# New homes for three tiles, a contiguous first load and 30 early matmuls in an encoder layer on eight cores

## The chip, the cores and the metric

One Trainium2 chip, all 8 cores, one program on each. The metric is the device time of the slowest core in microseconds (us). Every core computes its own 256 of the 2,048 tokens; nothing passes between cores.

## What is computed

One layer of a streaming encoder, in float32, on x of 2,048 tokens by 1,024 features:

```python
h = _rmsnorm(x, mix_norm[l])
z = h @ w_in[l]
u, v, q, f, i, og, gates = _split_cols(z, IN_SIZES)
a = _gmlp_branch(gelu(u), gelu(v), ...)           # blocks of 128 tokens
b = _hgrn2_branch(q, f, i, og, ...)               # gated recurrence over all tokens, state 4 x 128 x 128
y = sigmoid(gate_a) * (a @ w_br_gm[l]) + sigmoid(gate_b) * (b @ w_br_hg[l])
x = x + y @ w_out[l]
h = _rmsnorm(x, ffn_norm[l])
x = x + _conv_ffn(h, w_up[l], conv_w[l], conv_b[l], w_down[l])
return _rmsnorm(x, final_norm)
```

## The kernel before

Each core carries the recurrence from its own beginning: it walks over 8 **tiles** of 256 tokens (tile 7 is its own), and for tiles 0 to 6 computes only what the state needs, the forget gates (`f`) and the values (`i`). For its own tile it then computes all the rest.

Every float32 operand is split in an upper part (`..._hi`, written by ScalarE as fp32r) and the rest (`..._lo`, by VectorE), and each product is three matmuls: hi x hi, hi x lo, lo x hi (helper `three`, lines 1241, 1242, 1248). Weights come in **units** of 128 x 8 x 128 numbers, 512 KB, one DMA each. Units 0 to 3 (forget columns) and 4 to 7 (values) stay in SBUF as `res_hi`, `res_lo`; 112 more are streamed through `raw`, `w_hi` and `w_lo`. x lies in `x_in`, two tiles side by side, and h in `h_hi` and `h_lo` in the same way. TensorE's work in order:

- Tile 0: four forget columns (24 matmuls each of 128x256; the first in line order 1308, 1310, 1314, as its inputs arrive), the token sums (`spread_sums`, L1276), then the values of both blocks (`first_values`, L1327 and 1333, and `values`, L1354 to 1356; 24 matmuls of 128x512 for each block).
- Tiles 1 to 7: four forget columns, the state's update (L1390), the values of two blocks. In the last block the stationary operand is not `h` but a reversed copy, `back_hi` and `back_lo`.
- 28 streamed units for q, og, u and the gates (24 matmuls of 128x258 each, moving operand `h[:, k, MAIN]`), 4 for v (72 of 128x512 together, moving operand `w_hi` and `w_lo`, stationary operand `h`), then the branches, w_out (moving `y`), the up projection (moving `hu` and `h2`, 44 units), and the down projection (moving `g`, 528 matmuls of 128x256).

In a forget column h is the moving operand and the resident unit the stationary one; in the values it is the other way round. Tiles are placed by hand, one after another (`room`, `place`), so the byte at which each begins in its partition follows from the sizes. Some of these **homes**, with the remainder by 512 that the change speaks of, each row of a tile being a multiple of 512 bytes unless said:

| tile | home before | mod 512 | home after | mod 512 |
|---|---|---|---|---|
| w_hi, w_lo (streamed units) | 28,800 on | 128 | the same | 128 |
| h_hi / h_lo | 61,568 / 77,952 | 128 | 61,760 / 78,144 | 320 |
| res units 0 to 3 (forget) | 163,136 on | 320 | 163,456 on | 128 |
| res units 4 to 7 (values) | 195,904 on | 320 | 196,416 on | 320 |
| back_hi / back_lo | 154,944 / 159,040 | 320 | 155,136 / 159,232 | 0 |
| g_hi / g_lo | 163,136 / 185,664 | 320 | 164,160 / 186,688 | 320 |
| h2_hi / h2_lo (rows of 1,032 bytes) | 61,568 / 77,952 | 128 | 62,592 / 78,976 | 128 |
| y_hi (rows of 1,032 bytes) | 163,136 | 320 | 163,456 | 128 |

`h[:, k, MAIN]` begins 1,016 bytes behind the home of h, so at 120 mod 512 before and at 312 after.

The beginning: SyncE issues all loads in one queue: params, x of tile 0 in four pieces of two k each (`load_first`), unit 0 behind the first piece, units 1 to 4, ident, units 5 to 7, x of tile 1, constants. ScalarE makes `h_hi` of k 0 and 1 (`first_hi`), all of `res_hi[0]` (`split_hi(0)`), h_hi of k 2 to 7, units 1 and 2, the squares of tile 0, units 3 to 6, then the root of the token sums (`root(0)`, L456, behind `spread_sums`), and unit 7. VectorE follows with the lower parts, and behind `root(0)` (its L782) does the factors, gates and scans of tiles 0 and 1 and h of tile 2 (`lower_h`, L802). TensorE waits for `ones` (a memset), then for `hi_made` and each k.

Of the kernel before, what the change touches and what calls it, by code (L numbers as in the profile page):

```python
# [15 lines left out]
FF = 2816  # L16
KF = FF // P
# [11 lines left out]
T = SEQ // CORES  # L29
# [108 lines left out]
def build(nc, x_t, w_units, par, masks_in, ident_in, gm_wt, ln_b, gm_bs, out):  # L138
# [59 lines left out]
    at_tok = room(KD * COL)  # L198
    kd_tok = place("kd_tok", [P, NH, T], F32, at_tok)
    i_tok = place("i_tok", [P, BLK, NH * P], F32, at_tok + HEADS)  # L200
    gate_b = place("gate_b", [P, KD, W], F32, at_tok)
    at_x = room(KD * T * 4)
    h_f32 = place("h_f32", [P, KD, T], F32, at_x)
# [5 lines left out]
    sumc_hi, sumc_lo = (place(n, [P, W], F32R, at_x + i * COL) for i, n in enumerate(("sumc_hi", "sumc_lo")))  # L209


    arena = room(2 * RESIDENT * UNIT)
    res_hi = [place(f"res_hi{u}", [P, KD, P], F32R, arena + 2 * u * UNIT) for u in range(RESIDENT)]
    res_lo = [place(f"res_lo{u}", [P, KD, P], F32R, arena + (2 * u + 1) * UNIT) for u in range(RESIDENT)]
    g_hi = place("g_hi", [P, KF, T], F32R, arena)
    g_lo = place("g_lo", [P, KF, T], F32R, arena + KF * T * 4)
    fin = place("fin", [P, BLK, KD, P], F32, at_h_hi)
    h2_hi, h2_lo = place("h2_hi", [P, KD, W], F32R, at_h_hi), place("h2_lo", [P, KD, W], F32R, at_h_lo)

    OWN_W = NH * T  # L220
    HALF = OWN_W // 2
# [6 lines left out]
    k_first = {s: place(f"k_first{s}", [P, HALF], F32, at_kf + n * HALF * 4) for n, s in enumerate(LEVELS)}  # L228
    og_act = place("og_act", [P, NH, W], F32, at_kf + len(LEVELS) * HALF * 4)
    assert at_kf + len(LEVELS) * HALF * 4 + NH * COL <= arena + 2 * NH * UNIT  # L230
    at_qr = arena + 2 * NH * UNIT
    q_right = {s: place(f"q_right{s}", [P, HALF], F32, at_qr + n * HALF * 4) for n, s in enumerate(LEVELS)}
    at_qk = at_qr + len(LEVELS) * HALF * 4
    qk, scores = place("qk", [P, OWN_W], F32, at_qk), place("scores", [P, OWN_W], F32, at_qk + HEADS)
    q_act = place("q_act", [P, NH, W], F32, at_qk + 2 * HEADS)
    qp = place("qp", [P, OWN_W], F32, at_qk + 2 * HEADS + NH * COL)
    assert at_qk + 3 * HEADS + NH * COL <= arena + 2 * RESIDENT * UNIT

    a_hi, a_lo = (place(n, [P, NH, W], F32R, at_kf + i * NH * COL) for i, n in enumerate(("a_hi", "a_lo")))
    a_f32 = place("a_f32", [P, NH, W], F32, at_kf + 2 * NH * COL)  # L240
# [9 lines left out]
    hu_hi, hu_lo = place("hu_hi", [P, KD, W], F32R, at_tok), place("hu_lo", [P, KD, W], F32R, at_kf)  # L250
    z = [place(f"z{n}", [P, W], F32, at_run + n * COL) for n in range(4)]
    z += [place(f"z{n}", [P, W], F32, at_x + n * COL) for n in range(4, EARLY)]
    assert 2 * KF * T * 4 <= at_qk - arena
    assert KD * COL <= 3 * HEADS and at_qk + KD * COL <= arena + 2 * RESIDENT * UNIT

    bank = [nc.alloc_psum_tensor(f"bank{i}", [P, 512], F32) for i in range(8)]

# [1 line left out]
    def sem(name):  # L259
        return nc.alloc_semaphore(name)  # L260

    par_in, ident_here, consts_in, out_sent = sem("par_in"), sem("ident_here"), sem("consts_in"), sem("out_sent")
    x_here = [sem("x_here0"), sem("x_here1")]
    x_first = [sem(f"x_first{i}") for i in range(KD // 2)]
    hx_hi_made, hx_lo_made = sem("hx_hi_made"), sem("hx_lo_made")
    first_sig, tok_inv_made = sem("first_sig"), sem("tok_inv_made")
    first_spread, inv_copied = sem("first_spread"), sem("inv_copied")
# [57 lines left out]
    def unit_end(m):  # L325
# [16 lines left out]
            return up_done, m - U_UP + 1  # L342
        return down_done, m - U_DOWN + 1

    def tokens_of(i):

        return slice(HALO + i * P, HALO + (i + 1) * P)
# [8 lines left out]
    @block.sync  # L356
    def _(sp):
        def load_first(i):

            sp.dma_start(x_in[:, 2 * i:2 * i + 2, half(0)], x_t[0, :, 2 * i:2 * i + 2, :]).then_inc(x_first[i], 16)  # L360

        def load_x(n):

            if n >= 2:
                sp.wait_ge(hn_made, 2 * (n - 1))
            sp.dma_start(x_in[:, :, half(n)], x_t[n]).then_inc(x_here[n % 2], 16)

        def load_unit(u):

            dst, here, _ = place_of(u)  # L370
            if u >= RESIDENT:
                m = u - RESIDENT
                sp.wait_ge(lo_made, m + 1 if m < RAW else u - RAW + 1)
            sp.dma_start(dst[:, :, :], w_units[u]).then_inc(here, 16)

        sp.dma_start(params[:, :], par).then_inc(par_in, 16)
        load_first(0)
        load_unit(0)
        for i in range(1, KD // 2):
            load_first(i)  # L380
        for u in range(1, 5):
            load_unit(u)
        consts = ((ident[:, :], ident_in), (gm_w[:, :, :], gm_wt), (lnb_row[:, :], ln_b.broadcast_to([P, NH * P])),
                  (bs_row[:, :], gm_bs.broadcast_to([P, NH * P])), (masks[:, :], masks_in))
        sp.dma_start(*consts[0]).then_inc(ident_here, 16)
        for u in range(5, RESIDENT):
            load_unit(u)
        load_x(1)
        for dst, src in consts[1:]:
            sp.dma_start(dst, src).then_inc(consts_in, 16)  # L390

        tiles_before = {RESIDENT: (2,), RESIDENT + 1: (3,), RESIDENT + 4: (4,), RESIDENT + 5: (5,),
                        RESIDENT + 6: (6,), RESIDENT + 7: (7,)}
# [23 lines left out]
    def _(act):  # L417
# [16 lines left out]

        def first_hi(n, k):

            act.wait_ge(x_here[n] if n else x_first[k // 2], 16)
            act.activation(h_hi[:, k, half(n)], x_in[:, k, half(n)], ACT.Copy, scale=par_col(C_MIXN + k)).then_inc(hx_hi_made, 1)

        def square(n):  # L440
            if n:
                act.wait_ge(x_here[n % 2], 16 * ((n + 1) // 2))

                act.wait_ge(*((hlo_made, 2 * (n - RAW_TILES)) if n > RAW_TILES else (spread_done, n)))
            act.activation(h_f32[:, :, :], x_in[:, :, half(n)], ACT.Square).then_inc(sq_made, 1)

        def upper_sum(n):

# [68 lines left out]
        act.activation(lower[:, 1, :], lower[:, 0, :], ACT.Exp).then_inc(exp_made, 1)  # L517

        act.wait_ge(par_in, 16)
        first_hi(0, 0)  # L520
        first_hi(0, 1)
        split_hi(0)
        for k in range(2, KD):
            first_hi(0, k)
        split_hi(1)
        split_hi(2)
# [198 lines left out]
    def _(dve):  # L725
# [47 lines left out]

        def first_lo(n, k):
            dve.wait_ge(hx_hi_made, n * KD + k + 1)
            dve.scalar_tensor_tensor(out=h_lo[:, k, half(n)], in0=x_in[:, k, half(n)], scalar=par_col(C_MIXN + k),
                                     in1=h_hi[:, k, half(n)].bitcast(F32), op0=ALU.mult, op1=ALU.subtract).then_inc(hx_lo_made, 1)

        def first_factors(n):
# [84 lines left out]
        dve.tensor_scalar(lower[:, 3, :], lower[:, 2, :], -1.0, 1.0, ALU.mult, ALU.add).then_inc(lower_made, 1)  # L864
        dve.wait_ge(lower_made, 1)
        dve.wait_ge(zeroed, 3)
        first_lo(0, 0)
        first_lo(0, 1)
        split_lo(0)
        for k in range(2, KD):  # L870
            first_lo(0, k)
        split_lo(1)
        split_lo(2)
# [361 lines left out]
    def _(pe):  # L1235
# [61 lines left out]
        def forget_column(n, h, between=None):  # L1297
            c = col_f(n, h)
            b = c % 2 if n else FIRST_BANKS[h]
            if n:  # L1300
                bank_free(c)
            pe.wait_ge(hi_made, RES_F + h + 1)
            if n == 0 and h == 0:

                hi, lo = res_hi[RES_F], res_lo[RES_F]
                for k in range(KD):
                    pe.wait_ge(hx_hi_made, k + 1)
                    pe.matmul(bank[0][:, 0:T], hi[:, k, :], h_hi[:, k, half(0)], start=k == 0, stop=False)  # L1308
                    pe.wait_ge(hx_lo_made, k + 1)
                    pe.matmul(bank[0][:, 0:T], hi[:, k, :], h_lo[:, k, half(0)], start=False, stop=False)  # L1310
                    if k == 1:
                        pe.wait_ge(lo_made, RES_F + 1)
                    for j in range(k + 1) if k == 1 else (k,) if k else ():
                        mm = pe.matmul(bank[0][:, 0:T], lo[:, j, :], h_hi[:, j, half(0)], start=False, stop=j == KD - 1)  # L1314
                mm.then_inc(col_done, 1)
                return
            three(bank[b][:, 0:T], res_hi[RES_F + h], res_lo[RES_F + h], lambda k: h_hi[:, k, half(n)],
                  lambda k: h_lo[:, k, half(n)], range(KD), wait_lo=RES_F + h + 1,
                  ready=input_ready(n) if h == 0 else None, between=between).then_inc(col_done, 1)
# [402 lines left out]
```

## Time and profile before

| | us |
|---|---|
| median of 3 runs (575.07 to 577.12) | 576.52 |
| profiled execution, its own time | 576.25 |
| its span, core 1 (the slowest; cores 572.3 to 574.5) | 574.5 |
| time of the execution outside that span | 1.75 |
| PE busy in the span | 557.5 |
| PE's first matmul | 10.24 |
| DVE busy / ACT busy | 432.4 / 311.2 |

The span counts from the first to the last instruction of the slowest core. PE is matmuls, PEld weight loads, DVE VectorE, ACT ScalarE. Matmuls overlap, so one lasts longer than its place in the stream; what counts is the distance from one start to the next, called **spacing** below, and got from a stretch of known count.

### The profile page before, as it was taken

To read this page: it belongs to the slowest core of one execution; us is meant where nothing else is said; L and a number is where in the kernel's file an instruction comes from. 1 tells how busy PE (TensorE), PEld (TensorE's weight loads), DVE (VectorE), ACT (ScalarE), POOL (GpSimd) and SP (SyncE) were. 2 spreads that over 40 slices of the span, in tenths; PEclk is the share of its full clock that TensorE was granted. 3 is DMA by queue.
4 is the path that set the end of the run, shared out by engine and by line. 5 is a ranking of instruction groups with operands and counts; after the bars stand their busy time and mean duration, and the time that the engine had idled before them with its cause. 6 is when DMAs were issued, how large, how long until landed. Compare 5 with 4: busy or idle time off the path is not lost.

```text
span 574.5 us, 10447 instructions; the slowest of 8 cores (572.3 to 574.5 us)
## 1 busy us (share of the span) xinstructions
PE 557.5 (97%) x4240; PEld 534.4 (93%) x4240; DVE 432.4 (75%) x776; ACT 311.2 (54%) x483; POOL 1.7 (0%) x8
## 2 busy tenths in 40 slices
PE   2999999999999999999999999999999999999995
PEld 2989989898989989989999999999999999999995
DVE  3699996876959465855857978789999888886552
ACT  4785555464635114436428564656777666657541
POOL 1000000000000000000000000000000000000000
PEclk9999999999999999999999999999999999999998
DMA  7963123030300002464332565554567555557652
GB/s 198 297 193 113 36 76 94 18 111 2 111 0 2 1 1 72 139 191 148 113 111 84 180 214 165 168 184 147 180 213 214 185 187 181 184 161 225 216 148 74
DMA packets 27712, 76.61 MB, mean 133 GB/s; under 512 B 2320, under 2 KB 10768, under 8 KB 27664
## 3 DMA queue, kind: packets, MB, share of 16 engines
q1 hardware_dynamic: 27664, 75.94, 42.8%
q8 instruction: 34, 0.56, 0.4%
q14 instruction: 14, 0.11, 0.1%
HBM read 74.88 MB, written 1.05 MB: 132 GB/s over the span
## 4 chain that ended last, share of the span: by engine, by line
PE 96%; DMA 1%; DVE 1%; ACT 0%; issue 0%; DVEq 0%; SPq 0%; ACTq 0%
PE bank L1241 23%; PE bank L1242 23%; PE bank L1248 23%; PE bank L1354 5%; PE bank L1356 5%; PE bank L1355 5%; PE bank L1390 2%; DMA raw<-w_units 1%; PE bank L1464 1%; PE bank L1369 1%; PE bank L1449 1%; PE bank L1448 1%; PE bank L1450 1%; PE bank L1308 0%; PE bank L1314 0%; PE bank L1310 0%
## 5 line engine op out<-in xcount | busy, mean ns | idle before, releaser
L743 DVE TENSOR_TENSOR w_lo<-raw,w_hi 128x1024 fp32r<-128x1024 f32 x116 | 141.4, 1221 | 69.1 <-ACT w_hi L428 69.0
L428 ACT ACTIVATE w_hi<-raw 128x1024 fp32r<-128x1024 f32 x116 | 122.5, 1057 | 72.0 <-PE bank L1248 40.5
L1241 PE MATMUL bank<-h_hi,w_hi 128*128 128x258 f32 x528 | 129.3, 282 | 0.0
L1242 PE MATMUL bank<-h_lo,w_hi 128*128 128x258 f32 x528 | 128.9, 282 | 0.0
L1241 PEld LDWEIGHTS bank<-h_hi,w_hi 128*128 128x128 f32 x528 | 99.6, 189 | 0.1
L1242 PEld LDWEIGHTS bank<-h_lo,w_hi 128*128 128x128 f32 x528 | 99.6, 189 | 0.1
L1248 PE MATMUL bank<-h_hi,w_lo 128*128 128x258 f32 x528 | 74.1, 282 | 0.0
L1248 PEld LDWEIGHTS bank<-h_hi,w_lo 128*128 128x128 f32 x528 | 67.7, 189 | 0.0
L1241 PE MATMUL bank<-h_hi,res_hi 128*128 128x256 f32 x248 | 61.5, 286 | 0.0
L1242 PE MATMUL bank<-h_lo,res_hi 128*128 128x256 f32 x248 | 60.0, 280 | 0.0
L1241 PEld LDWEIGHTS bank<-h_hi,res_hi 128*128 128x128 f32 x248 | 47.0, 190 | 0.0
L1242 PEld LDWEIGHTS bank<-h_lo,res_hi 128*128 128x128 f32 x248 | 47.0, 190 | 0.0
L1354 PE MATMUL bank<-res_hi,h_hi 128*128 128x512 f32 x112 | 44.3, 395 | 0.0
L1356 PE MATMUL bank<-res_lo,h_hi 128*128 128x512 f32 x112 | 44.2, 395 | 0.0
L1355 PE MATMUL bank<-res_hi,h_lo 128*128 128x512 f32 x112 | 44.2, 394 | 0.0
L1242 PE MATMUL bank<-g_lo,w_hi 128*128 128x256 f32 x176 | 41.1, 276 | 0.0
L1241 PE MATMUL bank<-g_hi,w_hi 128*128 128x256 f32 x176 | 41.1, 276 | 0.0
L1165 DVE SCALAR_TENSOR_TENSOR conv<-bank,params,conv 128x256 f32<-128x256 f32 x78 | 37.5, 481 | 2.0 <-ACT conv L679 0.6
L1248 PE MATMUL bank<-h_hi,res_lo 128*128 128x256 f32 x248 | 34.1, 279 | 0.0
L1242 PEld LDWEIGHTS bank<-g_lo,w_hi 128*128 128x128 f32 x176 | 33.0, 188 | 0.0
L1241 PEld LDWEIGHTS bank<-g_hi,w_hi 128*128 128x128 f32 x176 | 33.0, 188 | 0.0
L1248 PEld LDWEIGHTS bank<-h_hi,res_lo 128*128 128x128 f32 x248 | 31.3, 188 | 0.0
(277 smaller groups left out, 1001.0 us busy)
## 6 DMA issues: line engine op xcount, KB each, us to landing
raw<-w_units SPq DMA_DIRECT2D x119, 512.0 KB, 4.2
x_in<-x_t SPq DMA_DIRECT2D x7, 1024.0 KB, 8.0
staged<-w_units SPq DMA_DIRECT2D x5, 512.0 KB, 11.3
x_in<-x_t SPq DMA_DIRECT2D x4, 256.0 KB, 9.2
out<-fin SPq DMA_DIRECT2D x4, 256.0 KB, 2.5
masks<-masks_in SPq DMA_DIRECT2D x1, 512.0 KB, 11.4
gm_w<-gm_wt SPq DMA_DIRECT2D x1, 256.0 KB, 15.3
lnb_row<-ln_b SPq DMA_DIRECT2D x1, 256.0 KB, 10.5
```

The lines of the kernel that those rows point to most:

```text
L428: act.activation(dst[:, :, :], src[:, :, :], ACT.Copy).then_inc(hi_made, 1)
L743: dve.tensor_tensor(lo[:, :, :], place_of(u)[0][:, :, :], hi[:, :, :].bitcast(F32), ALU.subtract).then_inc(lo_made, 1)
L1165: op = dve.scalar_tensor_tensor(out=buf[:, :], in0=up_column(n)[:, tap:T + tap], scalar=par_col(C_CW + 2 * KF * tap + f + j * KF), in1=buf ...
L1241: pe.matmul(dst, hi[:, k, :], rhs_hi(k), start=first and n == 0, stop=False)
L1242: pe.matmul(dst, hi[:, k, :], rhs_lo(k), start=False, stop=False)
L1248: mm = pe.matmul(dst, lo[:, k, :], rhs_hi(k), start=False, stop=last and n == len(ks) - 1)
L1354: pe.matmul(dst, hi, res_hi[u][:, cols, :], start=k == 0, stop=False)
L1355: pe.matmul(dst, lo, res_hi[u][:, cols, :], start=False, stop=False)
L1356: mm = pe.matmul(dst, hi, res_lo[u][:, cols, :], start=False, stop=k == KD - 1)
L1369: mm = pe.transpose(bank[4 + g][:, i * P:(i + 1) * P], keys[:, h, b * P:(b + 1) * P], ident[:, :])
L1390: mm = pe.matmul(bank[6][:, cols], kd_tok[:, h, b * P:(b + 1) * P], i_tok[:, b, cols], start=b == 0, stop=b == BLK - 1)
L1448: pe.matmul(bank[2 + c][:, :], h_hi[:, k, at], hi[:, cols, :], start=k == 0, stop=False)
```

## The change

It does five things: (1) `h` moves to 320 mod 1024, forget units to 128 mod 512, value units to 320 mod 512, with `g` and `h2` placed so that their remainders stay; (2) x of tile 0 goes to a buffer of its own, `x_early`, in which a partition's 8 KB are contiguous, by two DMAs of 512 KB in place of four of 256 KB; (3) 30 matmuls of `ones` by `ones` run on TensorE ahead of the first column, into bank 7, read by nothing; (4) unit 0 is split in two halves on ScalarE and VectorE, with semaphores of their own; (5) the first column waits for the halves.

```diff
+WARM = 30
...
+    def line_up(residue, modulus=1024):
+        top[0] += (residue - top[0]) % modulus
+
+    line_up(320)
     at_h_hi, at_h_lo = room(KD * 2 * T * 4), room(KD * 2 * T * 4)
...
+    x_early = place("x_early", [P, KD, T], F32, at_tok)
...
-    arena = room(2 * RESIDENT * UNIT)
-    res_hi = [place(f"res_hi{u}", [P, KD, P], F32R, arena + 2 * u * UNIT) for u in range(RESIDENT)]
-    res_lo = [place(f"res_lo{u}", [P, KD, P], F32R, arena + (2 * u + 1) * UNIT) for u in range(RESIDENT)]
-    g_hi = place("g_hi", [P, KF, T], F32R, arena)
-    g_lo = place("g_lo", [P, KF, T], F32R, arena + KF * T * 4)
+    line_up(128, 512)
+    arena = room(2 * NH * UNIT)
+    line_up(320, 512)
+    at_qr = room(2 * NH * UNIT)
+    at_res = [(at_qr if u >= RES_I else arena) + 2 * (u % NH) * UNIT for u in range(RESIDENT)]
+    res_hi = [place(f"res_hi{u}", [P, KD, P], F32R, at) for u, at in enumerate(at_res)]
+    res_lo = [place(f"res_lo{u}", [P, KD, P], F32R, at + UNIT) for u, at in enumerate(at_res)]
+    at_g = arena + (320 - arena) % 1024
+    g_hi = place("g_hi", [P, KF, T], F32R, at_g)
+    g_lo = place("g_lo", [P, KF, T], F32R, at_g + KF * T * 4)
     fin = place("fin", [P, BLK, KD, P], F32, at_h_hi)
-    h2_hi, h2_lo = place("h2_hi", [P, KD, W], F32R, at_h_hi), place("h2_lo", [P, KD, W], F32R, at_h_lo)
+    at_h2 = (128 - at_h_hi) % 1024
+    h2_hi, h2_lo = (place(n, [P, KD, W], F32R, at + at_h2) for n, at in (("h2_hi", at_h_hi), ("h2_lo", at_h_lo)))
...
+    def x_of(n):
+
+        return x_in[:, :, half(n)] if n else x_early
...
-            sp.dma_start(x_in[:, 2 * i:2 * i + 2, half(0)], x_t[0, :, 2 * i:2 * i + 2, :]).then_inc(x_first[i], 16)
+            sp.dma_start(x_early[:, CHUNKS[i], :], x_t[0, :, CHUNKS[i], :]).then_inc(x_first[i], 16)
...
-        first_hi(0, 0)
-        first_hi(0, 1)
-        split_hi(0)
-        for k in range(2, KD):
+        for k in range(3):
+            first_hi(0, k)
+        act.wait_ge(raw_in[0], 16)
+        act.activation(res_hi[0][:, CHUNKS[0], :], raw[0][:, CHUNKS[0], :], ACT.Copy).then_inc(first_hi_made, 1)
+        first_hi(0, 3)
+        act.activation(res_hi[0][:, CHUNKS[1], :], raw[0][:, CHUNKS[1], :], ACT.Copy).then_inc(hi_made, 1)
+        for k in range(4, KD):
             first_hi(0, k)
...
         pe.wait_ge(consts_made, 1)
+        for _ in range(WARM):
+            pe.matmul(bank[7][:, 0:P], ones[:, :], ones[:, :], start=True, stop=True)
         for h in range(NH):
             forget_column(0, h)
```

On TensorE at the very beginning of the program the order before is this (`res_hi_125` is unit 0, lines 1308 and 1310 its first column):

```order
L1308 MATMUL bank<-h_hi,res_hi_125 128x256
L1310 MATMUL bank<-h_lo,res_hi_125 128x256
L1308 MATMUL bank<-h_hi,res_hi_125 128x256
L1310 MATMUL bank<-h_lo,res_hi_125 128x256
L1314 MATMUL bank<-h_hi,res_lo_133 128x256 x2
```

and now (lines moved by the edit; unit 0 is `res_hi_126`):

```order
L1429 MATMUL bank<-ones 128x128 x30
L1339 MATMUL bank<-h_hi,res_hi_126 128x256
L1341 MATMUL bank<-h_lo,res_hi_126 128x256
L1339 MATMUL bank<-h_hi,res_hi_126 128x256
L1341 MATMUL bank<-h_lo,res_hi_126 128x256
L1347 MATMUL bank<-h_hi,res_lo_134 128x256 x2
```

The 30 matmuls stand ahead of the first column, which itself keeps its order. On SyncE, the queue of loads at the beginning before (`raw_49` is unit 0, `raw_50` unit 1):

```order
L376 DMA params<-par 128x209
L360 DMA x_in<-x_t 128x2x256
L374 DMA raw_49<-w_units 128x1024
L360 DMA x_in<-x_t 128x2x256 x3
L374 DMA raw_50<-w_units 128x1024
```

and now:

```order
L394 DMA params<-par 128x209
L378 DMA x_early<-x_t 128x1024
L392 DMA raw_49<-w_units 128x1024
L378 DMA x_early<-x_t 128x1024
L392 DMA raw_50<-w_units 128x1024
```

The bytes and the order of the units are the same; four pieces of x in rows of 256 numbers have become two in rows of 1,024, and unit 0 now stands behind half of x, not a quarter.

## Rows read from the trace of the kernel before

**Rows 1.** Waits of PE: engine, line, waited for; us in total, times, longest.

```profile
PE bank L1308 <- ACT res_hi L428: 10.2, 1, 10.2
PE bank L1628 <- DVE diag L1213: 0.8, 1, 0.8
```

**Rows 2.** Windows by stage: stretch, us, PE busy (x), PEclk, DMA share, GB/s.

```profile
17.70:25.17 7.47, 7.47 (x68) 1.00 1.01 327
101.25:104.08 2.83, 2.83 (x27) 1.00 0.02 8
104.08:115.28 11.20, 11.20 (x50) 1.00 0.00 0
212.46:217.91 5.45, 5.45 (x25) 1.00 0.00 0
217.91:240.76 22.85, 22.85 (x193) 1.00 0.34 111
240.76:257.10 16.34, 16.34 (x74) 1.00 0.61 171
355.61:378.77 23.16, 23.16 (x194) 1.00 0.53 161
506.32:566.17 59.85, 59.85 (x530) 1.00 0.56 168
```

**Rows 3.** Timeline of PE, core 1, first column: start us, us, engine, line.

```profile
10.24 0.55 PE L1308 MATMUL bank<-h_hi,res_hi 128*128 128x256 f32 x1 [10.24 <-ACT res_hi L428]
...
17.33 0.41 PE L1241 MATMUL bank<-h_hi,res_hi 128*128 128x256 f32 x1
17.55 0.31 PE L1242 MATMUL bank<-h_lo,res_hi 128*128 128x256 f32 x1
```

**Rows 4.** Timelines of PE, core 4 (two rows), then core 2 (two rows).

```profile
8.93 0.55 PE L1308 MATMUL bank<-h_hi,res_hi 128*128 128x256 f32 x1 [8.93 <-ACT res_hi L428]
...
12.41 0.28 PE L1314 MATMUL bank<-h_hi,res_lo 128*128 128x256 f32 x1
...
8.54 0.55 PE L1308 MATMUL bank<-h_hi,res_hi 128*128 128x256 f32 x1 [8.54 <-ACT res_hi L428]
...
16.28 0.28 PE L1241 MATMUL bank<-h_hi,res_hi 128*128 128x256 f32 x1
```

**Rows 5.** Timeline, core 1: memset of ones, and four fp32 matmuls of 128x128.

```profile
0.84 0.17 DVE L849 MEMSET ones<- 128x128 f32 x1 [0.84 <-PEq L1714]
...
37.68 1.05 PE L1404 MATMUL bank<-gm_w,lnb_row 128*128 128x128 f32 x8
38.57 0.60 PE L1289 MATMUL bank<-diag,ones 128*128 128x256 f32 x2
```

**Rows 6.** Timeline of ACT, core 1: unit 6, a table load and root(0).

```profile
22.79 1.06 ACT L428 ACTIVATE res_hi<-staged 128x1024 fp32r<-128x1024 f32 x1 [1.04 <-DMA staged<-w_units]
23.87 1.28 ACT L456 ACT_TABLE_LOAD   x1
25.71 0.26 ACT L456 ACTIVATE tok_rms<-bank,eps 128x2 f32<-128x2 f32 x1 [0.56 <-PE bank L1276]
```

**Rows 7.** DMA packets in three windows: 8 to 10, 12.5 to 14.5, 22.5 to 25 us.

```profile
DMA packets 287, 0.30 MB, mean 149 GB/s; under 512 B 17, under 2 KB 280, under 8 KB 287
DMA packets 225, 0.83 MB, mean 414 GB/s; under 512 B 22, under 2 KB 23, under 8 KB 225
DMA packets 728, 0.86 MB, mean 346 GB/s; under 512 B 16, under 2 KB 658, under 8 KB 728
```

**Rows 8.** DVE before tile 2: window (stretch, us, DVE busy), timeline; PE's first column there.

```profile
38.59:65.81 27.22, 26.29 (x55) 1.00 0.25 78
...
63.46 2.35 DVE L802 TENSOR_TENSOR h_lo<-h_f,h_hi 128x1024 fp32r<-128x1024 f32 x2
...
65.22 0.36 PE L1241 MATMUL bank<-h_hi,res_hi 128*128 128x256 f32 x1
```

More of the change, by code:

```diff
@@ L230, in build @@
     assert at_kf + len(LEVELS) * HALF * 4 + NH * COL <= arena + 2 * NH * UNIT
-    at_qr = arena + 2 * NH * UNIT
     q_right = {s: place(f"q_right{s}", [P, HALF], F32, at_qr + n * HALF * 4) for n, s in enumerate(LEVELS)}
@@ L236, in build @@
     qp = place("qp", [P, OWN_W], F32, at_qk + 2 * HEADS + NH * COL)
-    assert at_qk + 3 * HEADS + NH * COL <= arena + 2 * RESIDENT * UNIT
+    assert at_qk + 3 * HEADS + NH * COL <= at_qr + 2 * NH * UNIT
     a_hi, a_lo = (place(n, [P, NH, W], F32R, at_kf + i * NH * COL) for i, n in enumerate(("a_hi", "a_lo")))
@@ L252, in build @@
     z += [place(f"z{n}", [P, W], F32, at_x + n * COL) for n in range(4, EARLY)]
-    assert 2 * KF * T * 4 <= at_qk - arena
-    assert KD * COL <= 3 * HEADS and at_qk + KD * COL <= arena + 2 * RESIDENT * UNIT
+    assert 2 * KF * T * 4 <= at_qk - at_g
+    assert KD * COL <= 3 * HEADS and at_qk + KD * COL <= at_qr + 2 * NH * UNIT
     bank = [nc.alloc_psum_tensor(f"bank{i}", [P, 512], F32) for i in range(8)]
@@ L263, in build @@
     x_here = [sem("x_here0"), sem("x_here1")]
-    x_first = [sem(f"x_first{i}") for i in range(KD // 2)]
+    x_first = [sem(f"x_first{i}") for i in range(len(CHUNKS))]
+    first_hi_made, first_lo_made = sem("first_hi_made"), sem("first_lo_made")
     hx_hi_made, hx_lo_made = sem("hx_hi_made"), sem("hx_lo_made")
@@ L378, in _ @@
         load_unit(0)
-        for i in range(1, KD // 2):
-            load_first(i)
+        load_first(1)
         for u in range(1, 5):
@@ L435, in first_hi @@
         def first_hi(n, k):
-            act.wait_ge(x_here[n] if n else x_first[k // 2], 16)
-            act.activation(h_hi[:, k, half(n)], x_in[:, k, half(n)], ACT.Copy, scale=par_col(C_MIXN + k)).then_inc(hx_hi_made, 1)
+            act.wait_ge(x_here[n] if n else x_first[k // (KD // 2)], 16)
+            act.activation(h_hi[:, k, half(n)], x_of(n)[:, k, :], ACT.Copy, scale=par_col(C_MIXN + k)).then_inc(hx_hi_made, 1)
         def square(n):
@@ L444, in square @@
                 act.wait_ge(*((hlo_made, 2 * (n - RAW_TILES)) if n > RAW_TILES else (spread_done, n)))
-            act.activation(h_f32[:, :, :], x_in[:, :, half(n)], ACT.Square).then_inc(sq_made, 1)
+            act.activation(h_f32[:, :, :], x_of(n)[:, :, :], ACT.Square).then_inc(sq_made, 1)
         def upper_sum(n):
@@ L775, in first_lo @@
             dve.wait_ge(hx_hi_made, n * KD + k + 1)
-            dve.scalar_tensor_tensor(out=h_lo[:, k, half(n)], in0=x_in[:, k, half(n)], scalar=par_col(C_MIXN + k),
+            dve.scalar_tensor_tensor(out=h_lo[:, k, half(n)], in0=x_of(n)[:, k, :], scalar=par_col(C_MIXN + k),
                                      in1=h_hi[:, k, half(n)].bitcast(F32), op0=ALU.mult, op1=ALU.subtract).then_inc(hx_lo_made, 1)
@@ L866, in _, with first_unit @@
         dve.wait_ge(zeroed, 3)
[L867 to L870, printed above, removed]
+        def first_unit(ks, made, lo):
+            dve.wait_ge(made, 1)
+            dve.tensor_tensor(res_lo[0][:, ks, :], raw[0][:, ks, :], res_hi[0][:, ks, :].bitcast(F32), ALU.subtract).then_inc(lo, 1)
+        for k in range(3):
+            first_lo(0, k)
+        first_unit(CHUNKS[0], first_hi_made, first_lo_made)
+        first_lo(0, 3)
+        first_unit(CHUNKS[1], hi_made, lo_made)
+        for k in range(4, KD):
             first_lo(0, k)
@@ L1301, in forget_column @@
                 bank_free(c)
-            pe.wait_ge(hi_made, RES_F + h + 1)
+            if n or h:
+                pe.wait_ge(hi_made, RES_F + h + 1)
             if n == 0 and h == 0:
@@ L1306, in forget_column @@
                 for k in range(KD):
+                    if k == 0:
+                        pe.wait_ge(first_hi_made, 1)
+                    if k == KD // 2:
+                        pe.wait_ge(hi_made, 1)
                     pe.wait_ge(hx_hi_made, k + 1)
@@ L1311, in forget_column @@
                     if k == 1:
+                        pe.wait_ge(first_lo_made, 1)
+                    if k == KD // 2:
                         pe.wait_ge(lo_made, RES_F + 1)
```

## Prediction

> **What bounds the kernel now.** I read the waits of PE first. One wait stands out: 10.2 us ahead of the first matmul, for unit 0's upper part; the next longest is 0.8, near the end [rows 1]. So from 10.24 to 566 us TensorE is the bound, and time can only go by an earlier start or a shorter spacing. I then cut the span into stages of known count and divided [rows 2], whose own counts include one or two neighbours that overlap the edge:
>
> - 128x256: the last forget column of tile 3, 24 matmuls in 2.83, 117.9 ns each; the down projection, 528 in 59.85, 113.4; forget columns 1 to 3 of tile 0, 66 in 7.47, 113.2.
> - 128x512: values of tile 3, 48 in 11.20, 233.3; the block with `back`, 24 in 5.45, 227.1; v, 72 in 16.34, 226.9.
> - 128x258: moving h, 192 in 22.85, 119.0; moving y, 192 in 23.16, 120.6.
>
> The reader is to see that one shape has two spacings at the same full clock. Beside the table of homes: for 128x256 the slow one has the moving tile at 128 and the stationary at 320, the fast one (down) the reverse; for 128x512 the slow one has unlike homes (320 and 128), both fast ones have like homes (320 and 320; 128 and 128). Tile 0 spoils a plain rule: its homes are those of the slow columns, and it ran fast on this core. So the homes look like what makes a slow rhythm possible, not certain.
>
> **The change, part by part.**
>
> *Homes, forget columns.* After it h (320, moving) against units 0 to 3 (128, stationary) is exactly the pair of the down projection. Price: 117.9 - 113.3 = 4.6 ns; the other bound is 0. Tile 0 has it already on this core, so tiles 1 to 7 count, 96 matmuls each.
>
> *Homes, values.* h and units 4 to 7 are both at 320, as in the `back` block: 233.3 - 227.0 = 6.3 ns, bound 0. It counts for 48 matmuls a tile in tiles 0 to 6 and 24 in tile 7.
>
> *Homes, losers.* v now pairs 128 with 320, and `back` goes to 0 against 320: unlike homes. No row has these pairs; bounds 0 and 9 ns (twice 118, less 227). I take the unlike pair's 6.3: 96 x 6.3 = **+0.6** (0 to 0.9).
>
> *Homes, streamed units.* h[MAIN] goes from 120 to 312 against 128, 28 units x 24 = 672 matmuls. A 258-column matmul doesn't end on a multiple of 512 bytes, so the two streams drift against each other, and 119.0 and 120.6 for quite different homes fit that: I take 0. Bounds: +1.6 ns (y), +1.1 us; and 113.4 x 258/256 = 114.2, -3.2 us. y, hu, a, b drift likewise: 0; they could give 0.2 either way by the same rows.
>
> The Trainium skill ("TensorE: Matmul & The Clock Gate", Part 2, step 1) says that PE has two independent SBUF read ports, so that loading the next weights takes nothing from the running matmul. By that the homes would do nothing at all; the two spacings of one shape [rows 2] speak against it as the whole story, and tile 0 keeps it alive. It is the first rival below.
>
> *Warm-up.* On core 1 the matmuls start 0.21 apart until 17.55 and 0.113 from 17.70 on [rows 2, 3]: 256 columns at 1.2, then at 2.4 GHz (the PEclk column reads 1.00 in both). The rise came 3.5 us after the first matmul on core 4 and 7.7 after on core 2 [rows 4]. The 30 matmuls of ones are fp32, two passes each: 8 passes of that shape take 0.89 us, 111 ns [rows 5], at full clock; at the lower one I scale as the 256-column ones do, 213 ns. They start when ones is set, at 1.05 [rows 5]. If the clock rises d later, they end at 1.05 + d + (60 - d/0.213) x 0.111: 9.4 for d = 3.5, 11.4 for 7.7; I take 10.4 (13.9 if ones don't raise it). The first column can't start sooner, even where data are there. Then 96 matmuls at 113.3 give 10.9, so the token sums come at 21.3 and root(0), which followed them by 0.5 [rows 6], at 21.9 against 25.71.
>
> *First load and unit 0.* Unit 0's half takes about half of a unit's 1.06 on ScalarE [rows 6] ahead of the first column: hidden behind the warm-up, 0; if the warm-up ended sooner it would be worth 0.5. x is what matters: units stand behind it in one queue, and root(0) stands on ACT behind unit 6 (landed 22.79, 1.06) and a table load (1.28), so not before 25.15 if nothing lands sooner [rows 6]. The queue ran at 149 GB/s where nearly all packets were x's under 2 KB, and at 414 where they were units' full ones [rows 7]. The 1.57 MB of x and unit 0 take 10.5 us at 149 and 3.8 at 414: up to 6.7 sooner. But later, packets of the same small size moved at 346 [rows 7], so size alone isn't it. I take 2.5 sooner (0 to 6.7), nearer to no gain because of that row: root(0) at 22.65, just behind what PE allows. So **-3.1** here; -0.6 if loads stay, -4.8 if they gain over 4 and the clock rises early.
>
> The Trainium skill ("DMA: Bandwidth & Descriptors", Specifications) gives 512 B as the least transfer for line rate; by it, 1,024-byte packets lose nothing and contiguous x gains nothing. The 346 row agrees, the 149 row does not; this is the second rival.
>
> *From root(0) to tile 2.* PE saves 48 x 6.3 + 96 x 4.6 + 48 x 6.3 = 1.05 us. But VectorE was busy 26.29 of 27.22 there and finished h_lo of tile 2 at 65.81, with PE already reading it from 65.22 [rows 8]: some 0.35 of slack for the second half (PE needs it 8 matmuls in, at 66.16). VectorE's chain hangs on root(0) and doesn't shorten, so part is lost as a wait at tile 2: **-0.6** (-0.35, the slack alone, to -1.05).
>
> *Tiles 2 to 7.* 576 x 4.6 = 2.65; 264 x 6.3 = 1.66: **-4.3**.
>
> Sum: -3.1 - 0.6 - 4.3 + 0.6 + 0 = -7.4 on the profiled execution's 576.25: **568.8**. Its median is 0.3 higher, within the spread shown; I leave it there.
>
> **Rivals.**
>
> 1. *Homes do nothing*; which rhythm a column falls into is chance at its entry. For: tile 0 with the old homes at 113.2. Against: all 24 or 48 of every later stage stay in one rhythm, the same from tile to tile. Only the beginning gains: 576.25 - 3.1 = 573.2.
> 2. *Loads gain nothing*, and root(0) stays behind unit 6 at 25.15. For: the 346 row. Then -0.6 - 0.6 - 4.3 + 0.6 = -4.9: 571.4.
> 3. *Slower: the new home of h hurts the streamed units.* Place: 672 matmuls of 128x258, from 217.9 on. If it is rhythm at entry for the rest (rival 1) but 312 against 128 here is a bad pair, the beginning's 3.1 is spent at 4.6 ns each (119.0 to 123.6); at twice the largest difference seen for 256 columns, 9.4, it costs 6.3: 579.5. Against: 119.0 to 120.6 for all homes seen.
> 4. *The streamed units fall into the fast rhythm too*, 114.2: 3.2 more, 565.6. Nothing in rows 2 shows a 258 at that.
>
> **How the numbers follow.** Forecast 0.63, rivals 0.13, 0.13, 0.04 and 0.07. The range takes in the second and fourth rival and just the first, 565.5 to 573.5, and with it the bounds of the load (568.8 + 2.5 and - 1.7). About 0.3%, 1.7 us, is what a measurement here tells from no change: faster means below 574.8. All but rival 3 do, save where 1 and 2 come together (575.7): faster 0.90, same 0.06, slower 0.04.
>
> **What would show it.** Right: forget columns of tiles 2 to 7 at 113, values at 227, v up to 230 or more, streamed units near 119; spacing at full clock before the first column; root(0) near 22.6, behind unit 6 rather than PE; a wait of some 0.4 us on VectorE at tile 2. Wrong: forget columns at 118 (rival 1), unit 6 landing past 22 (rival 2), streamed units past 123 (rival 3), or a first column that is still at 0.21 (ones don't raise the clock).

## Result, and the profile after

The changed kernel takes 573.0 us (median of 5 runs, 572.5 to 573.3) against 576.5; the ratio is 0.9937, 95% interval 0.9926 to 0.9948. It is faster by 3.5 us, where 7.7 against this median were forecast (568.8).

First the slowest core of the profiled execution, core 5: the waits of TensorE (engine, line, waited for; us in total, times, longest).

```profile
PE bank L1339 <- ACT res_hi L540: 1.2, 1, 1.2
PE bank L1439 <- POOL gm_w L430: 1.1, 1, 1.1
PE bank L1429 <- DVE ones L869: 1.1, 1, 1.1
```

The wait of 10.2 us for unit 0 [rows 1] is filled: L1429 are the passes of ones, L1339 the first column, which stands 1.2 behind the upper part of unit 0. The second row is new: on this core the bias waits for POOL. Two timelines of core 5, TensorE and then POOL, show why.

```profile
36.31 0.94 PE L1439 MATMUL bank<-gm_w,lnb_row 128*128 128x128 f32 x6 [1.06 <-POOL gm_w L430]
```

```profile
35.95 0.31 POOL L430 MEMSET gm_w<- 64x256 f32 x1 [33.98 <-DMA masks<-masks_in]
```

POOL cuts `gm_w` after one semaphore for four constants, and the last of them, the masks, lands at 35.84 here. TensorE now reaches the bias at about 35 and loses 1.06 us; the other seven cores, whose masks landed at 33 or sooner, lose nothing.

Everything else I read on core 1, the core shown of before. The windows by stage answer to [rows 2] (stretch, us, PE busy, PEclk, DMA share, GB/s).

```profile
88.45:90.49 2.04, 2.04 (x21) 1.00 0.03 8
98.16:100.99 2.83, 2.83 (x26) 1.00 0.05 17
100.99:111.91 10.92, 10.92 (x51) 1.00 0.01 2
207.68:213.17 5.49, 5.49 (x25) 1.00 0.00 0
213.17:236.21 23.04, 23.04 (x193) 1.00 0.36 115
236.21:252.71 16.50, 16.50 (x74) 1.00 0.52 167
351.61:374.71 23.10, 23.10 (x194) 1.00 0.53 163
502.23:562.12 59.89, 59.89 (x531) 1.00 0.56 168
```

I call 113 ns the fast and 118 the slow spacing of a 128x256 matmul. By the same counts as before, most of column 0 of tile 3 is fast (18 matmuls in 2.04, 113.3 ns), but column 3 is slow, at 117.9 as before. Values 227.5 (before 233.3), `back` 228.8 (227.1), h against the streamed units 120.0 (119.0), v 229.2 (226.9), y 120.3 (120.6), down 113.4 (113.4). So one of the four forget columns became fast, not all. The timeline of tile 3 shows where they part.

```profile
87.42 0.49 PE L1402 MATMUL bank<-ident,keys 128*128 128x128 f32 x3
...
87.98 0.28 PE L1267 MATMUL bank<-h_hi,res_hi 128*128 128x256 f32 x1
88.10 0.28 PE L1268 MATMUL bank<-h_lo,res_hi 128*128 128x256 f32 x1
88.22 0.28 PE L1267 MATMUL bank<-h_hi,res_hi 128*128 128x256 f32 x1
...
88.79 0.28 PE L1268 MATMUL bank<-h_lo,res_hi 128*128 128x256 f32 x1
88.90 0.28 PE L1267 MATMUL bank<-h_hi,res_hi 128*128 128x256 f32 x1
89.01 0.28 PE L1268 MATMUL bank<-h_lo,res_hi 128*128 128x256 f32 x1
...
90.49 1.95 PE L1423 MATMUL bank<-i_tok,kd_tok 128*128 128x128 f32 x16
...
92.39 0.28 PE L1268 MATMUL bank<-h_lo,res_hi 128*128 128x256 f32 x1
92.51 0.28 PE L1267 MATMUL bank<-h_hi,res_hi 128*128 128x256 f32 x1
92.63 0.28 PE L1268 MATMUL bank<-h_lo,res_hi 128*128 128x256 f32 x1
```

Column 0 begins behind the key transposes (L1402) at 0.12 a matmul, slips to 0.11 at the sixth, and stays there. Then comes the state update of the tile before (L1423), and column 1 begins at 0.12 behind it. It doesn't slip, nor do columns 2 and 3, which follow with only two small sums inside column 2. On all eight cores this holds in every tile from 3 to 7.

The beginning, TensorE and then ScalarE (the answer to [rows 3, 6]):

```profile
1.06 9.66 PE L1429 MATMUL bank<-ones 128*128 128x128 f32 x60 [1.06 <-DVE ones L869]
10.81 0.39 PE L1339 MATMUL bank<-h_hi,res_hi 128*128 128x256 f32 x1
11.04 0.28 PE L1341 MATMUL bank<-h_lo,res_hi 128*128 128x256 f32 x1
11.15 0.28 PE L1339 MATMUL bank<-h_hi,res_hi 128*128 128x256 f32 x1
...
22.94 0.50 PE L1302 MATMUL bank<-ones,h_f 128*128 128x1 f32 x4
23.30 0.49 PE L1360 MATMUL bank<-res_hi,h_hi 128*128 128x512 f32 x1
```

```profile
21.02 1.06 ACT L445 ACTIVATE res_hi<-staged 128x1024 fp32r<-128x1024 f32 x1 [0.98 <-DMA staged<-w_units]
22.09 1.28 ACT L473 ACT_TABLE_LOAD   x1
23.48 0.26 ACT L473 ACTIVATE tok_rms<-bank,eps 128x2 f32<-128x2 f32 x1
```

The first column starts at full clock (11.04 to 11.15 is 0.11), at 10.81 where it was 10.24. The 96 matmuls and their waits take 12.1 where they took 14.9, and root(0) comes at 23.48 for 25.71. It stands 0.54 behind the start of the token sums (L1302, 22.94), as it did before the change (0.53); unit 6 and the table load on ScalarE end 0.1 ahead of it. So on this core it is TensorE that sets root(0), with ScalarE close by. On the other seven cores root(0) follows the table load directly. Taken stretch by stretch on this core: to root(0) -2.2; from there to tile 2 (first matmul at 62.52, before 65.22) -0.5; tiles 2 to 7 (to the stream at 213.17, before 217.91) -2.0; the stream up to y (351.61, before 355.61) +0.7; behind it +0.1. That is -3.9. The slowest core of the profiled execution also carries the 1.06 at the bias.

### The profile page after: what moved, and what is told of

The parts are those of the page before. It is cut to its first block, busy times and chain, and to the rows that moved or that the text cites. A ratio compares the mean times of both kernels' runs of the same rounds, so it can differ in the third digit from the quotient of the medians.

```text
span 571.4 us, 10568 instructions; the slowest of 8 cores (569.6 to 571.4 us)
## 1 busy us (share of the span) xinstructions
PE 561.1 (98%) x4300; PEld 539.9 (94%) x4300; DVE 432.4 (76%) x777; ACT 311.2 (54%) x484; POOL 1.7 (0%) x8
## 3 DMA queue, kind: packets, MB, share of 16 engines
HBM read 74.88 MB, written 1.05 MB: 133 GB/s over the span
## 4 chain that ended last, share of the span: by engine, by line
PE 92%; SPq 3%; DMA 3%; DVE 1%; issue 0%; ACT 0%; DVEq 0%; POOL 0%; ACTq 0%; POOLq 0%
PE bank L1274 23%; PE bank L1267 23%; PE bank L1268 23%; PE bank L1387 4%; PE bank L1388 4%; PE bank L1389 4%; DMA masks<-masks_in 3%; PE bank L1423 2%; SPq L407 2%; SPq L392 1%; PE bank L1499 1%; PE bank L1402 1%; PE bank L1483 1%; PE bank L1485 1%; PE bank L1484 1%
## 6 DMA issues: line engine op xcount, KB each, us to landing
masks<-masks_in SPq DMA_DIRECT2D x1, 512.0 KB, 14.9
```

## Experiments

Each was compared with the kernel before on the same chip; ratios are to it.

**1. The homes alone.** The kernel before with the placing of h, of the resident units, of g and of h2 as changed, and nothing else:

```diff
+    line_up(320)
     at_h_hi, at_h_lo = room(KD * 2 * T * 4), room(KD * 2 * T * 4)
...
+    line_up(128, 512)
-    arena = room(2 * RESIDENT * UNIT)
+    arena = room(2 * NH * UNIT)
+    line_up(320, 512)
+    at_qr = room(2 * NH * UNIT)
```

> The kernel before with the new homes alone; loads, unit 0 and the beginning of TensorE as before. Theory A (homes set the spacing of the values, and of a forget column only where it is entered out of the key transposes; the beginning gave the other half of the gain): values at 227, column 0 of tiles 2 to 7 at 113 to 114, columns 1 to 3 at 118, v and back at 229, the 258-column matmuls of h at about 120; from the first value to the stream 2.4 us less, in the stream up to the y stage 0.7 more, so about 574.8 (ratio 0.997). Rival B (homes do nothing, all of the gain is the beginning's): 576.5 (ratio 1.000), values at 233. Rival C (the forget columns stay at 118 in the changed kernel only because it enters the stage at another moment): columns 1 to 3 at 113 here, 572.8 or less (0.994).

574.7 us, ratio 0.9966 (0.9953 to 0.9979). Windows of core 1: tile 3 whole, and its values.

```profile
87.50:112.53 25.03, 25.03 (x173) 1.00 0.19 64
100.83:111.74 10.91, 10.91 (x50) 1.00 0.00 0
```

A tile takes 25.03 as in the changed kernel (before 25.42). Theory A stands; rival B falls, and so does rival C, that the columns stayed slow only because the changed kernel comes to them at another moment.

**2. The beginning alone.** The changed kernel without the three `line_up` calls and with the arena in one piece, as before.

> The changed kernel with the homes of before; contiguous x, unit 0 in halves and the 60 passes of ones stay. Theory A (the beginning gains 0.9 us on the median core and 2.2 on the slowest of before): 574.3 to 575.2 (ratio 0.996 to 0.998), values at 233, forget columns at 118. Rival B (the beginning is all of the gain): 573.0 (0.994). Rival D (the beginning gains the 3.1 us of the prediction, and the new homes lose a part of it again): 573.4 or less (0.9945).

574.5 us, ratio 0.9967 (0.9955 to 0.9980). Windows of core 1, tile 3 and the stream up to y:

```profile
88.38:113.80 25.42, 25.42 (x173) 1.00 0.19 63
215.64:353.34 137.70, 137.70 (x1087) 1.00 0.48 146
```

Theory A holds, and rivals B and D fall. So homes and beginning gave about 2 us each, and together they gave 3.5, which is their sum within the uncertainty. What unit 0 in two halves gave by itself was not tried.

**3. The update behind column 3.** On TensorE (VectorE's sum of the state moves behind `lower_h`, with `decay` doubled by the tile's parity):

```diff
             forget_column(n, 0)
-            if n > 1:
-                update(n - 1)
             forget_column(n, 1)
...
             forget_column(n, 3)
+            update(n - 1)
             if n == 1:
-                update(0)
                 spread_sums(2)
```

> The changed kernel with the state update of tile n-1 moved from behind column 0 to behind column 3 (and the state's sum on VectorE moved behind h_lo, with two columns of decay). Theory E (a column keeps the spacing with which the one ahead of it ended; the fp32 update puts it at 118): columns 1 to 3 of tiles 2 to 7 follow column 0 at 113 to 114, 432 matmuls by 4.6 ns = 2.0 us less than the changed kernel: 571.0 (ratio to before 0.9905). Rival F (the 118 is columns 1 to 3's own, by their units): still 118 there, 573.0 or, if the values now wait for the update, up to 575.

570.9 us, ratio 0.9904 (0.9888 to 0.9921), as theory E said. Windows of core 1, tile 3: the last 32 forget matmuls, and the whole tile.

```profile
93.71:97.35 3.64, 3.64 (x34) 1.00 0.38 124
86.11:110.83 24.72, 24.72 (x174) 1.00 0.20 65
```

3.64 / 32 is 113.8 ns, and a tile takes 24.7 instead of 25.0. On cores 4 and 5, column 0 of tile 2 stayed at 118, and its columns 1 to 3 then stayed at 118 with it; on core 7 the first 64 matmuls of that tile ran at 113, and the last 32, behind the small sums in column 2, at 118. So the spacing is handed on from matmul to matmul, fast or slow, and what cuts in can change it. Rival F falls.

**4. Waits ahead of every pair.**

```diff
-                  ready=input_ready(n) if h == 0 else None, between=between).then_inc(col_done, 1)
+                  ready=input_ready(n) if n or h == 0 else None, between=between).then_inc(col_done, 1)
```

> The changed kernel with the waits for h that column 0 has ahead of each pair of matmuls put into columns 1 to 3 too (they are long fulfilled there). Theory E (what ran ahead of the column sets the spacing): columns 1 to 3 still at 118, 573.0 (ratio 0.994). Rival G (column 0 is fast because its waits shift the matmuls): columns 1 to 3 fall to 113 to 114 within the column, up to 2.0 us less, 571.0 (0.9905).

572.6 us, ratio 0.9938 (0.9924 to 0.9953): columns 1 to 3 of tiles 2 to 7 are at 118, one tile of one core apart. Rival G falls.

**5. No passes of ones.**

```diff
-WARM = 30
+WARM = 0
```

> The changed kernel without the 60 passes of ones. Theory H (the passes raise the clock before the first column, and save 3.0 us from the first column to the first value, 15.4 to 12.4, of which the later unit 0 gives 2.1 back): without them the first column starts at about the same 10.9 but at half clock, its first matmuls 0.21 apart, and the first value comes 2 to 3 us later: 575.0 to 576.0 (ratio 0.9975 to 0.999). Rival I (root(0) and the units behind x set the first value anyway, the passes only fill a wait): 573.0 (0.994).

574.9 us, ratio 0.9961 (0.9949 to 0.9974), so the passes are worth some 1.4 us of the changed kernel's gain by the ratios, give or take 1. The timeline of core 1 (its first column starts at 12.02) has the clock rising only at 17:

```profile
16.64 0.41 PE L1339 MATMUL bank<-h_hi,res_hi 128*128 128x256 f32 x1
16.85 0.41 PE L1341 MATMUL bank<-h_lo,res_hi 128*128 128x256 f32 x1
17.07 0.34 PE L1347 MATMUL bank<-h_hi,res_lo 128*128 128x256 f32 x1
```

0.21 apart is the half clock, 1.2 GHz: the same spacing stands at a granted clock of 0.51 in experiment 10, though the PEclk column reads 1.00 for it at the start of a program. The loss is less than H's 2 to 3 us; the mechanism is H's.

**6. x in four pieces again.** With unit 0 behind the first piece, and the splits of h and unit 0 in that order:

```diff
-            sp.dma_start(x_early[:, CHUNKS[i], :], x_t[0, :, CHUNKS[i], :]).then_inc(x_first[i], 16)
+            sp.dma_start(x_in[:, 2 * i:2 * i + 2, half(0)], x_t[0, :, 2 * i:2 * i + 2, :]).then_inc(x_first[i], 16)
...
-        load_first(1)
+        for i in range(1, KD // 2):
+            load_first(i)
```

> The changed kernel with x of tile 0 loaded as before, in four pieces of 1,024-byte packets with unit 0 behind the first. Rival 2 of the prediction (contiguous x gains nothing): unit 6 lands within 0.5 us of the changed kernel's, the first column still stands behind the passes of ones at about 10.4, and the time is 573.0 (ratio 0.994) or up to 0.5 less. The prediction's term (contiguous x brings the units 1 to 2.5 us sooner): unit 6 lands 1 us or more later than in the changed kernel, the first value comes up to 1 us later, 573.5 to 574.5 (0.995 to 0.9965).

574.0 us, ratio 0.9951 (0.9938 to 0.9963); the interval overlaps the changed kernel's. Three rows of DMA packets from 3 to 9 us on core 1, one execution each: before, changed, and this kernel.

```profile
DMA packets 605, 0.98 MB, mean 163 GB/s; under 512 B 36, under 2 KB 477, under 8 KB 605
```

```profile
DMA packets 406, 1.50 MB, mean 250 GB/s; under 512 B 40, under 2 KB 40, under 8 KB 406
```

```profile
DMA packets 1025, 1.38 MB, mean 230 GB/s; under 512 B 65, under 2 KB 896, under 8 KB 1025
```

Small packets moved at 163 in one execution and at 230 in another, contiguous ones at 250: most of what looked like their price on core 1 was that execution. Over the eight cores the split of unit 6 starts at 22.1 (median) before, 21.4 in the changed kernel, 22.2 here. Over all the traces of this case, the three kernels with x in pieces have that median at 21.8 to 22.2, and the eleven with contiguous x at 20.9 to 22.0, 21.3 in the middle. So contiguous x is worth some 0.7 us there, where 2.5 were taken. By the Trainium skill ("DMA: Bandwidth & Descriptors", Specifications), with 512 B as enough for line rate, it would be worth nothing; the traces lie between that and my term. Unit 6 may not be all that the pieces cost: the slowest core of the profiled execution, core 2, waits 1.45 us for unit 1 behind column 0, and then runs column 1 at a granted clock of 0.50 (16 to 18 us).

**7. All three homes moved by the same amount.** h and value units at 128, forget units at 448 (mod 512), so that only the streamed units see another difference:

```diff
-    line_up(320)
+    line_up(128)
...
-    line_up(128, 512)
+    line_up(448, 512)
     arena = room(2 * NH * UNIT)
-    line_up(320, 512)
+    line_up(128, 512)
```

> The changed kernel with h at 128 and the value units at 128, the forget units at 448 (mod 512): all three moved by the same 320, so that the differences between moving and stationary home are those of the changed kernel, and h and v stand to the streamed units (128) as before the change. Theory J (the difference of the two homes counts, not the homes): values at 227, column 0 at 113 to 114, tiles as in the changed kernel (25.0 us each), but h against the streamed units back at 119.0 and v at 227, the stream up to the y stage 137.7 instead of 138.4: 572.3 (ratio 0.9925). Rival K (the homes themselves count): forget columns all at 118 as before, tiles of 25.1, and 573.0 or more.

572.8 us, ratio 0.9926 (0.9912 to 0.9939). Core 1, tile 4 and the stream up to y:

```profile
112.18:137.21 25.03, 25.03 (x173) 1.00 0.20 63
212.66:350.65 137.99, 137.99 (x1087) 1.00 0.47 145
```

The tiles are those of the changed kernel with quite other homes: the difference counts, and rival K falls. The stream gets back 0.44 of 0.73, less than J said: v is at 227 again, while part of h's 258-column matmuls stays at 120. The gain in time is within the uncertainty.

**8. Both together.** The edits of 3 and 7 in one kernel.

> The homes of e7_shift_homes (h and value units at 128, forget units at 448) and the update behind column 3 as in e3_update_last, in one kernel. Theories E and J together: tiles of 24.7, the stream up to y in 137.7, 570.2 (ratio 0.989). If only E holds: 570.9 (0.9904); if the shifted homes take the fast spacing away: 572 to 573.

571.3 us, ratio 0.9902 (0.9887 to 0.9917), not under experiment 3. The tiles are at 24.71 and the stream at 138.0, but the slowest core of the profiled execution, core 1, has this on its timeline:

```profile
37.11 1.16 PE L1436 MATMUL bank<-gm_w,lnb_row 128*128 128x128 f32 x8 [1.15 <-POOL gm_w L430]
```

**9. The masks later.** Experiment 8, with the masks on a semaphore of their own, behind the third streamed unit (they are 512 KB by the profile, not the 384 of the expectation):

```diff
-                  (bs_row[:, :], gm_bs.broadcast_to([P, NH * P])), (masks[:, :], masks_in))
+                  (bs_row[:, :], gm_bs.broadcast_to([P, NH * P])))
...
             load_unit(u)
+            if u == RESIDENT + 2:
+                sp.dma_start(masks[:, :], masks_in).then_inc(masks_here, 16)
```

> e8_shift_update with the masks (384 KB, wanted only far behind) taken off the semaphore on which the cut of gm_w waits, and loaded behind the third streamed unit instead of ahead of it. Theory L (the wait for the masks ahead of the bias, 1.06 us on one core of the changed kernel and 1.1 on the slowest of e8, is the cost of a TensorE that is there sooner): no wait longer than 0.5 us at the bias on any core, the slowest core up to 1 us shorter: 570.4 (ratio to before 0.9885). Rival M (the wait is another transfer's, or the masks now delay the streamed units or x of tiles 3 and 4): the wait stays or comes back in tiles 2 to 4, 571.3 or more.

570.3 us, ratio 0.9888 (0.9869 to 0.9908), the shortest median of all, though its interval overlaps experiment 3's. In the profiled execution no core waits at the bias. That fits theory L, but the wait comes and goes: it stands on one core of the changed kernel (1.06) and of experiments 8 (1.15), 4 (0.5) and 11 (0.2), and on none in the seven other experiments in which the masks share the semaphore. The gain over experiment 8 is 1.1 us, 0.8 by the ratios, about what the wait cost there; the two intervals overlap.

**10. Fewer passes of ones.** Experiment 9 with 22 matmuls instead of 30.

```diff
-WARM = 30
+WARM = 22
```

> e9_masks_later with 44 passes of ones instead of 60. Theory N (on most cores the passes, not unit 0, are what the first column waits for): they end 16 x 0.112 = 1.8 us sooner where the clock has risen, the first column is then behind unit 0, at about 10.2 on the median core instead of 10.6, and the time 0.2 to 0.5 less than e9. Rival O (unit 0 is what the first column waits for, or root(0) and the units of tile 0 set the first value): the same time as e9, within 0.2. Rival P (fewer passes don't raise the clock before the first column): the first column has matmuls 0.21 apart, and the time is 1 us or more above e9.

571.7 us, ratio 0.9915 (0.9900 to 0.9930): 1.4 slower than experiment 9. None of the three theories has it quite. The clock did rise under the 44 passes, but the last of them starts at 7.5 to 8.7 over the cores, and the first column still waits for unit 0. Core 1 (timeline, window), then core 6 (timeline):

```profile
11.16 0.54 PE L1339 MATMUL bank<-h_hi,res_hi 128*128 128x256 f32 x1 [3.34 <-ACT res_hi L543]
11.49 0.42 PE L1341 MATMUL bank<-h_lo,res_hi 128*128 128x256 f32 x1
11.71 0.42 PE L1339 MATMUL bank<-h_hi,res_hi 128*128 128x256 f32 x1
```

```profile
11.16:14.27 3.11, 3.11 (x14) 0.51 1.03 354
```

```profile
11.01 0.39 PE L1339 MATMUL bank<-h_hi,res_hi 128*128 128x256 f32 x1 [2.39 <-ACT res_hi L543]
11.24 0.28 PE L1341 MATMUL bank<-h_lo,res_hi 128*128 128x256 f32 x1
11.36 0.28 PE L1339 MATMUL bank<-h_hi,res_hi 128*128 128x256 f32 x1
```

After standing idle for 3.34 us, core 1 runs its first 14 matmuls at a granted clock of 0.51; core 6, idle for 2.39, keeps the full clock. In all, the five cores that stood idle longest fell to the half clock in this column, and the three others did not. So the passes don't only raise the clock, they hold it until the data are there, and the 60 of the change end just about then (the last starts at 9.4 to 10.7 over the cores, the first column at 10.6 to 11.6).

**11. One transpose ahead of column 1.**

```diff
                 update(n - 1)
+                if n < OWN:
+                    pe.transpose(bank[7][:, 3 * P:4 * P], ident[:, :], ident[:, :])
             forget_column(n, 1)
```

> The changed kernel with one transpose of the identity into an unused quarter of bank 7 between the update and column 1 in tiles 2 to 6 (its result is not read). Theory Q (the kind of instruction just ahead decides: transposes let a column fall to 113, the update doesn't): columns 1 to 3 of tiles 2 to 6 fall to 113 to 114; 360 matmuls x 4.6 ns = 1.7 us less, 0.6 more for the five transposes, 571.9 (ratio 0.992). Rival R (the moment at which the first matmul starts against what is still running decides, whatever the kind): no rule from the kind alone; columns may stay at 118, then 573.6 (0.995).

573.1 us, ratio 0.9938 (0.9923 to 0.9953). Core 1, tile 3:

```profile
91.04 0.27 PE L1447 MATMUL bank<-ident 128*128 128x128 f32 x1
...
93.98 0.28 PE L1267 MATMUL bank<-h_hi,res_hi 128*128 128x256 f32 x1
...
94.92 0.28 PE L1267 MATMUL bank<-h_hi,res_hi 128*128 128x256 f32 x1
```

The second and third of these rows stand eight matmuls apart, 117.5 ns each. Columns 1 to 3 are at 118, and a tile is 0.11 longer, the transpose. One transpose is not the eight that stand ahead of column 0, but the traces of the kernels before this one speak against theory Q too. In tile 1 of the changed kernel, columns 2 and 3 each have four key transposes ahead of them. Over the eight cores, 8 of these 16 columns turned from 118 to 113 there, 7 from 113 to 118, and one stayed at 113. Nor does the update always leave a column slow. Wherever column 0 was fast, column 1 was slow behind the update; but in four tiles where column 0 had stayed at 118 (tile 2 on core 0 in experiment 4, on cores 4 and 5 in experiment 5 and on core 1 in experiment 7), column 1 ran at 113. So the kind of what cuts in does not decide alone; rival R, the moment, is left, but no run tests it.

**12. Like homes for the forget columns.** Experiment 3 with the forget units at 320 as h is:

```diff
-    line_up(128, 512)
+    line_up(320, 512)
     arena = room(2 * NH * UNIT)
```

> e3_update_last with the forget units at 320 too, so that h and all resident units have like homes (difference 0 instead of 192 mod 512). Theory J (the difference decides whether the fast spacing of a 128x256 column can be kept; down, at 113, has a difference of 192): with 0 the columns of tiles 2 to 7 are at 118, 24 x 4 x 6 = 576 matmuls x 4.6 ns = 2.6 us more than e3_update_last: 573.6 (ratio 0.995), values still at 227. Rival S (any difference does once the columns follow one another): 113, and 570.9 (0.9904).

575.2 us, ratio 0.9977 (0.9967 to 0.9987): 4.2 above experiment 3, more than either theory gave. Rival S falls, and J is right that no column is fast. Core 1, tile 3: the last 32 forget matmuls, and the whole tile.

```profile
96.75:100.59 3.84, 3.84 (x34) 1.00 0.63 183
88.76:114.08 25.32, 25.32 (x174) 1.00 0.24 64
```

3.84 / 32 is 120.0 ns, a third level, and every column of tiles 1 to 7 is there on all eight cores. A tile takes 25.32 for 24.72; six of them make 3.6 of the 4.2 us. The 128x512 values beside them have like homes and are at 227. So the pair that suits 512 columns is the worst one seen for 256.

## Why the prediction missed

The direction was right and the time lies in the range, but the gain came out at less than half of the forecast.

- **Tiles 2 to 7, forecast -4.3, measured -2.0.** This is the step that failed: "576 x 4.6" = 2.65, every forget column at 113.3 once its homes are those of the down projection. The values' part held (10.92 against 11.20, 5.8 ns each; 264 x 5.8 = 1.5). Of the forget columns only column 0 turned fast, some 0.1 a tile, which makes about 0.5. The new homes make the fast spacing common: with them, column 0 slips to it in every tile from 3 to 7 on all cores, and with like homes no column does (experiments 1, 2, 12). They are not its condition: with the old homes, columns 1 to 3 of tile 0 ran fast on cores 1 and 7 before the change and on core 6 in experiment 2, and column 0 of tile 2 on cores 5 to 7 before the change. What ran ahead of a column then has a part in whether the fast spacing is taken and handed on (experiment 3). In the down projection nothing comes between the columns; the update between columns 0 and 1 was in [rows 2]' own stage and was not weighed. The forecast had named the spacing's dependence on the entry as part of rival 1, but put homes and entry against each other; both have a part.
- **The beginning, forecast -3.1 (root(0) at 22.65), measured -2.2 on this core.** The passes raised the clock and ended about when forecast (10.7 against 10.4). The load was mis-sized: the split of unit 6 came 1.8 sooner on this core and 0.7 on the median core, for 2.5. TensorE's part was mis-sized too: the 96 matmuls, forecast at 113.3 each or 10.9, took 12.1, as the first column has waits and the other three, fast on this core before the change, ran at 118 with the new homes. So root(0), forecast behind unit 6 with TensorE ready 0.75 sooner, followed the token sums here, at 23.48 for 22.65; on the other seven cores it did follow unit 6. And core 1 was the latest starter of before: the first value comes 0.9 sooner on the median of the eight cores. The slowest core sets the time, so core 1's late start mattered to the metric, but its 2.2 isn't what every core gains.
- **From root(0) to tile 2, forecast -0.6, measured -0.5,** and that by luck. The wait for VectorE that was to take some 0.45 of a saving of 1.05 didn't come; the saving itself was smaller. Tile 1's values gave 0.3 as reckoned, but its forget columns 0.1 for 0.44 and tile 0's values 0.1 for 0.3.
- **v and `back`, forecast +0.6, measured +0.2** (16.50 for 16.34, 5.49 for 5.45). The unlike pair of v costs 2.3 ns a matmul, not 6.3.
- **Streamed units, forecast 0, measured +0.5 to 0.6** (+0.73 up to y, less v's 0.16). h at 312 costs 0.8 to 1.0 ns each over 672 matmuls: rival 3's mechanism at a fifth of its lower price, 4.6.
- **Not seen: the masks.** With TensorE sooner at the bias, a semaphore that the masks share holds it for 1.06 on the core that is slowest in the profile. What this costs in the median is not shown: moving them gave 0.8 to 1.1 (experiment 9), with intervals that overlap.

By the Trainium skill ("TensorE: Matmul & The Clock Gate", Part 2, step 1) the weight load and the running matmul read SBUF by independent ports, and by that alone homes wouldn't matter. Experiments 3 and 12 differ in the forget units' home alone, and their columns run at 113.8 and 120.0: here the measurement decides, and homes do matter. Which accesses get in each other's way, no run shows.

Open: why homes matter at all; why a column of tiles 3 to 7 slips to 113 behind the transposes and not behind the update, when either does otherwise in tiles 1 and 2; why the loads of the first 8 us move at 163 in one execution and at 230 in another.

## What to carry to other kernels

A spacing seen in one stage need not hold in another where the homes, or what precedes the matmuls, differ: before multiplying by a count, look at the first matmuls behind every change of instruction. It is worth trying to move a small piece of other work out of a run of equal matmuls to its end (some 2 us here for moving one update). When a critical engine gets somewhere sooner, look at each semaphore it meets there for a transfer that it doesn't need.

## What the runs showed that I had not expected

- Three spacings of one 128x256 matmul at one granted clock: 113.3, 117.9 and 120.0 ns, by the homes of its operands and by what ran ahead; with 512 columns, 227 to 229 and 233.
- The best pair for 512 columns (like homes) is the worst seen for 256. Shifting the homes of h and of the resident units together by 320 left the changed kernel's tiles at 25.03.
- Passes of ones that end too early are worse than their count suggests: 16 fewer cost 1.4 us, and the half clock came back on the five cores that had stood idle for longest.
